# Token-tile seams around the expert stages, and another order of the first expert loads

**Profiler page.** One profiled execution on the slowest core, in us unless ns is written; L12 is line 12 of the kernel. 1 busy time (PEld: TensorE's weight loads), 2 busy tenths in 40 slices (PEclk: granted clock), 3 DMA queues, 4 the chain that ended last, 5 costly groups with the idle time before them and its releaser, 6 DMA issues.

```text
span 1115.2 us, 12362 instructions
## 1 busy us (share of the span) xinstructions
PE 987.7 (89%) x5076; PEld 582.9 (52%) x5076; DVE 460.5 (41%) x1007; ACT 236.8 (21%) x454; POOL 37.3 (3%) x34
## 2 busy tenths in 40 slices
PE   5897789857799999997999899899997899999884
PEld 4743368723543333334998766566666443333231
DVE  4344268432412222225668738833454312222114
ACT  2122133201000000003535445413241000000001
POOL 1011133010000000000000000000000000000000
PEclk9988889968699999998999999989997899999998
DMA  8431220005799999996474214324547499999992
GB/s 326 176 127 75 76 76 1 1 0 211 320 429 426 428 428 425 429 427 265 160 294 152 105 64 157 129 92 166 195 160 327 169 430 426 429 427 428 427 428 101
DMA packets 20894, 276.33 MB, mean 248 GB/s; under 512 B 2400, under 2 KB 2528, under 8 KB 3680
## 3 DMA queue, kind: packets, MB, share of 16 engines
q1 hardware_dynamic: 20544, 273.44, 59.8%
q10 hardware_dynamic: 288, 2.02, 0.4%
HBM read 274.40 MB, written 1.05 MB: 247 GB/s over the span
## 4 chain that ended last, share of the span: by engine, by line
PE 58%; issue 24%; DVE 9%; DMA 4%; ACT 3%; POOL 1%; SPq 0%; ACTq 0%; POOLq 0%; DVEq 0%
PE bank L992 9%; PE bank L596 8%; PE bank L1180 5%; PE bank L1008 4%; PE bank L633 3%; PE bank L634 3%; PE bank L635 3%; DMA more_slots<-in_w_dn 3%; PE bank L608 3%; PE bank L827 1%; DVE mixers L1671 1%; PE bank L583 1%; PE bank L843 1%; DVE mixers L1675 1%; DVE weight_rest L1671 1%
## 5 line engine op out<-in xcount | busy, mean ns | idle before, releaser
L992 PE MATMUL bank<-more_slots,experts 128*64 128x512 f32 x544 | 123.7, 597 | 1.4 <-DMA more_slots<-in_w_gu 0.8
L992 PE MATMUL bank<-weight_ring,experts 128*64 128x512 f32 x480 | 108.6, 597 | 5.8 <-DMA weight_ring<-in_w_gu 5.4
L1671 DVE TENSOR_TENSOR weight_rest<-weight_ring,w_hi 128x1024 fp32r<-128x1024 f32 (+1 forms) x72 | 83.7, 1193 | 63.1 <-ACT w_hi L1508 62.9
L596 PE MATMUL bank<-weight_ring,mixers 128*128 128x512 f32 (+1 forms) x224 | 95.2, 585 | 2.9 <-DVE mixers L1671 2.9
L1671 DVE TENSOR_TENSOR resid<-resid,bank 128x512 f32<-128x512 f32 x72 | 48.2, 683 | 106.8 <-PE bank L1026 71.3
L1508 ACT ACTIVATE w_hi<-weight_ring 128x1024 fp32r<-128x1024 f32 (+1 forms) x72 | 71.5, 1032 | 46.9 <-DMA weight_ring<-in_w_in 17.8
L633 PE MATMUL bank<-w_hi,x_lo 128*128 128x512 f32 (+1 forms) x176 | 71.6, 407 | 5.9 <-issue 5.8
L1464 ACT ACTIVATE yg_hi<-bank 128x512 fp32r<-128x512 f32 x32 | 18.8, 595 | 270.3 <-PE bank L1008 270.3
L1671 DVE TENSOR_TENSOR experts<-bank,consts 128x512 f32<-128x512 f32 (+1 forms) x34 | 22.6, 664 | 129.8 <-PE bank L965 121.7
L1008 PE MATMUL bank<-more_slots,experts 128*64 128x512 f32 x320 | 73.1, 598 | 2.4 <-DMA more_slots<-in_w_dn 2.4
L992 PEld LDWEIGHTS bank<-more_slots,experts 128*64 128x64 f32 x544 | 36.9, 137 | 67.1 <-issue 65.2
(11 more groups left out here) (293 smaller groups left out, 1428.5 us busy)
## 6 DMA issues: line engine op xcount, KB each, us to landing
more_slots<-in_w_gu SPq DMA_DIRECT2D x34, 2048.0 KB, 21.4
weight_ring<-in_w_gu SPq DMA_DIRECT2D x30, 2048.0 KB, 22.4
more_slots<-in_w_dn SPq DMA_DIRECT2D x20, 2048.0 KB, 27.6
weight_ring<-in_w_dn SPq DMA_DIRECT2D x12, 2048.0 KB, 17.7
weight_ring<-in_w_mg SPq DMA_DIRECT2D x8, 2048.0 KB, 7.7
weight_ring<-in_w_in SPq DMA_DIRECT2D x6, 2048.0 KB, 10.2
weight_ring<-in_w_in_a SPq DMA_DIRECT2D x5, 2048.0 KB, 8.0
weight_ring<-in_w_out SPq DMA_DIRECT2D x4, 2048.0 KB, 7.9
```

The lines of the kernel that those rows point to most:

```text
L596: t = e.matmul(f.ap[:, 0:width], xT[:, k, i * P:(i + 1) * P], w[:, k, 0:width], start=k == 0, stop=k == KD - 1)
L992: t = e.matmul(f.ap[H64[y], :], xg[:, 4 * h + d, 64 * y:64 * y + 64], w[:, y, d, :], start=h == 0 and d == 0, stop=h == 1 and d == 3)
L1671: return e.tensor_tensor(o, a, b, op)
```

**Starting point.**

- time, median of 3 runs: 1115.9 us (1115.73 to 1117.36)
- profiled execution: time, span: 1116.96 us, 1115.2 us
- TensorE matmuls busy: 987.7 us (89% of the span)
- VectorE, ScalarE, GpSimd busy: 460.5, 236.8, 37.3 us
- HBM read: 274.40 MB, 247 GB/s over the span
- mean granted TensorE clock: 0.941 of full

**Computes.**

```python
def first_block(...):
    ...
    x = x + mixed @ w_out[l]
    xn = rms_norm(x, ffn_norm[l])
    x = x + hierarchical_moe(xn, ...)

def hierarchical_moe(xn, w_gr, b_gr, w_er, b_er, w_gate, w_up, w_down):
    g_logits = (xt @ w_gr + b_gr).astype(jnp.float32)          # 4 groups
    p_g = jax.nn.softmax(g_logits, axis=-1)
    g_idx = jnp.argmax(g_logits, axis=-1)
    p_sel = p_g[rows, g_idx]
    e_logits = (xt @ w_er + b_er)...[rows, g_idx]              # 4 experts of the group
    top_v, top_i = lax.top_k(e_logits, TOP_K_IN_GROUP)         # 2 of them
    wts = jax.nn.softmax(top_v, axis=-1) * p_sel[:, None]
    ...
    for e in range(N_EXPERTS):
        hdn = jax.nn.silu(xt @ w_gate[e]) * (xt @ w_up[e])
        y = y + gate[:, e:e + 1] * (hdn @ w_down[e])

def reference(...):
    x = first_block(...)
    return second_block(x, ...)   # hybrid mixer, the same kind of experts, a last rms_norm
```

**Modification.**

- The output projection's last product is interleaved with router work: as soon as a part of the residual is complete its unscaled rows are turned, and the router runs on the first token tile beside the projection of the second. The 1/rms factor is put on the logits afterwards. The router's product now has the weights stationary and four quarters of partitions, which one more matmul with `quarters` sums.
- Norms (before the experts, before the second mixers, and the last) are done per token tile, as is the store of the output.
- The best of four is chosen by ranks (how many are larger, or equal and earlier) in place of maximum, comparison and priority.
- The first seven expert loads of a stage go to slots in another order. Two or three of the slots beyond the ring are filled from a point at the start of the output projection (`early`), the others after it; `mixT` moves to the arena's end, away from them. Later loads follow the same cycle of seven.
- The last pair's results come ahead of all of its scatters; the register loads of the top count (`value_load`) move to the last pair.

```diff
@@ -167,13 +167,20 @@
     return order
 
 
+def first_slots(tag, at):
+
+
+    r = [(at + k) % NSLOT for k in range(NSLOT)]
+    return [r[0], 3, 4, 5, r[1], r[2], 6] if tag == "_1" else [r[0], 3, 4, r[1], r[2], 5, 6]
+
+
 def load_plan():
 
     plan = []
     for tag, mixers in (("_1", MIX1_LOADS), ("_2", MIX2_LOADS)):
         plan += [(name, k % NSLOT) for k, name in enumerate(mixers)]
-        plan += [(name, (len(mixers) + k) % NSLOT if k < NSLOT else k % (NSLOT + NMORE))
-                 for k, name in enumerate(expert_loads(tag))]
+        slots = first_slots(tag, len(mixers))
+        plan += [(name, slots[k % (NSLOT + NMORE)]) for k, name in enumerate(expert_loads(tag))]
     return plan
...
-    for p in range(PAIRS + 2):
+    for p in range(PAIRS + 1):
         g, q = p // 2 + 1, 2 * (p % 2)
...
+    for j in range(2):
+        add("result", PAIRS - 1, j)
+    for i in range(NT):
+        for j in range(2):
+            add("scatter", PAIRS - 1, j, i)
+    for i in range(NT):
+        for j in range(2):
+            add("scattered", PAIRS - 1, j, i)
...
@@ -648,7 +669,11 @@
                             e.matmul(f.ap, x2_lo[:, k, rows], wh[:, j, :], start=k == 0, stop=False)
                             e.matmul(f.ap, x2_hi[:, k, rows], wh[:, j, :], start=False, stop=False)
                             t = e.matmul(f.ap, x2_hi[:, k, rows], wl[:, j, :], start=False, stop=k == KD - 1)
+                        if i == 1 and c < 3:
+                            route_beside("_2", c)
                     t.then_inc(f.full, 1)
+                    if i == 0:
+                        route_beside("_2", None)
...
-            for j in range(2):
-                project_tokens(f"out{j}", mixT)
-
-
-            def route(tag, m, router):
-                e.wait_ge(normed.sem, normed.at("moe" + tag))
-                turn_rows("xT" + tag, m.xn, KD)
-                f = bank[("xT" + tag, 6)]
-                e.wait_ge(f.free, f.turn)
-                f = claim("logits" + tag)
-                rt = router.rearrange("p (k n) -> p k n", k=KD)
-                for i in range(NT):
-                    for k in range(KD):
-                        t = e.matmul(f.ap[:, i * 20:(i + 1) * 20], m.xT[:, k, i * P:(i + 1) * P], rt[:, k, :],
-                                     start=k == 0, stop=k == KD - 1)
+            def turn_for_router(tag, m, i, h):
+
+                added = bank[(OUT_OF[tag][h], i)]
+                e.wait_ge(added.free, added.turn)
+                f = claim(("xT" + tag, i, h))
+                for d in range(4):
+                    t = e.transpose(f.ap[:, d * P:(d + 1) * P], resid[:, i, (4 * h + d) * P:(4 * h + d + 1) * P], ident)
                 t.then_inc(f.full, 1)
-                e.wait_ge(route_v.sem, route_v.at("mask" + tag))
+
+            def router_parts(tag, m, i):
+
+                for h in range(2):
+                    e.wait_ge(bank[("xT" + tag, i, h)].free, bank[("xT" + tag, i, h)].turn)
+                f = claim(("router" + tag, i))
+                rt = C("router" if tag == "_1" else "router_2").rearrange("p (k n) -> p k n", k=KD)
+                for k in range(KD):
+                    t = e.matmul(f.ap[32 * (k % 4):32 * (k % 4) + 32, 0:P], rt[:, k, :], m.xT[:, k, i * P:(i + 1) * P],
+                                 start=k < 4, stop=k >= 4)
+                t.then_inc(f.full, 1)
+
+            def router_sum(tag, m, i):
+                e.wait_ge(bank[("router" + tag, i)].free, bank[("router" + tag, i)].turn)
+                f = claim(("logits" + tag, i))
+                e.matmul(f.ap[:, 0:20], m.part[:, i, :], C("quarters"), start=True, stop=True).then_inc(f.full, 1)
+
+            def route_beside(tag, c):
+
+                m = main[tag].m
+                if c is None:
+                    turn_for_router(tag, m, 0, 0)
+                    turn_for_router(tag, m, 1, 0)
+                elif c == 0:
+                    turn_for_router(tag, m, 0, 1)
+                elif c == 1:
+                    router_parts(tag, m, 0)
+                elif c == 2:
+                    router_sum(tag, m, 0)
+
+            project_tokens("out0", mixT)
+            w = load.slot("out1").rearrange("p (k n) -> p k n", n=512)
+            arrived("out1")
+            for i in range(NT):
+                f = claim(("out1", i))
+                for k in range(KD):
+                    t = e.matmul(f.ap, mixT[:, k, i * P:(i + 1) * P], w[:, k, :], start=k == 0, stop=k == KD - 1)
+                    if i == 1 and k % 2 and k < KD - 1:
+                        route_beside("_1", k // 2)
+                t.then_inc(f.full, 1)
+                if i == 0:
+                    route_beside("_1", None)
+            released["out1"] = (f.full, f.filled)
+
+            def route(tag, m):
+                turn_for_router(tag, m, 1, 1)
+                router_parts(tag, m, 1)
+                router_sum(tag, m, 1)
                 f = claim("places" + tag)
-                for i in range(NT):
-                    if i:
-                        e.matmul(f.ap[:, 16 * i:16 * i + 16], C("ones"), m.mask[:, 0, :], start=True, stop=False)
-                    e.matmul(f.ap[:, 16 * i:16 * i + 16], C("before"), m.mask[:, i, :], start=i == 0, stop=True)
-                for i in range(NT):
-                    t = e.matmul(f.ap[:, 32:48], C("ones"), m.mask[:, i, :], start=i == 0, stop=i == NT - 1)
-                t.then_inc(f.full, 1)
+                e.wait_ge(route_v.sem, route_v.at("mask0" + tag))
+                e.matmul(f.ap[:, 0:16], C("before"), m.mask[:, 0, :], start=True, stop=False)
+                e.matmul(f.ap[:, 16:32], C("ones"), m.mask[:, 0, :], start=False, stop=False)
+                e.matmul(f.ap[:, 32:48], C("ones"), m.mask[:, 0, :], start=False, stop=False)
+                e.wait_ge(route_v.sem, route_v.at("mask1" + tag))
+                e.matmul(f.ap[:, 16:32], C("before"), m.mask[:, 1, :], start=False, stop=False)
+                e.matmul(f.ap[:, 32:48], C("ones"), m.mask[:, 1, :], start=False, stop=True).then_inc(f.full, 1)
 
...
+                            if p == PAIRS - 1:
+                                e.wait_ge(counted.sem, counted.at(x.tag))
+                                top = e.value_load(m.top_i[0:1, 0:1])
                         f = claim("scattered", p, j, i)
...
-                route(tag, main[tag].m, router)
-                e.wait_ge(counted.sem, counted.at(tag))
-                top = e.value_load(main[tag].m.top_i[0:1, 0:1])
-                experts(main[tag])
+            def moe(tag):
+                route(tag, main[tag].m)
+                top = experts(main[tag])
                 with e.If(top > CAP):
...
-                e.wait_ge(last.free, last.turn)
+            def route(tag, m, dst, src, there):
+                for i in range(NT):
+                    added = bank[(OUT_OF[tag][1], i)]
+                    e.wait_ge(added.free, added.turn)
+                    tile_square("moe" + tag, i, m.xn, m.stat)
+                    f = read(bank[("router" + tag, i)])
+                    e.activation(m.part[:, i, :], f.ap[:, 0:P], ACT.Copy).then_inc(f.free, 1)
+                    e.wait_ge(root.sem, root.at(f"moe{tag}{i}"))
+                    e.activation(m.xn_hi[:, i, :], resid[:, i, :], ACT.Copy, scale=m.stat[:, NT + i:NT + i + 1]).then_inc(
+                        route_a.sem, route_a.give(f"xn_hi{i}{tag}"))
                 e.dma_start(dst, src).then_inc(there, 16)
-                rows_square("moe" + tag, resid, m.xn, m.stat)
-                e.wait_ge(normed.sem, normed.at("moe" + tag))
-                e.activation(m.xn_hi, m.xn, ACT.Copy).then_inc(route_a.sem, route_a.give("xn_hi" + tag))
                 e.wait_ge(route_v.sem, route_v.at("group_gap" + tag))
                 e.activation(m.gd, m.gd, ACT.Exp).then_inc(route_a.sem, route_a.give("group_exp" + tag))
                 e.wait_ge(route_v.sem, route_v.at("expert_gap" + tag))
-                e.activation(m.m2, m.m2, ACT.Exp).then_inc(route_a.sem, route_a.give("expert_exp" + tag))
+                e.activation(m.gap, m.gap, ACT.Exp).then_inc(route_a.sem, route_a.give("expert_exp" + tag))
...
-                norm_rows("moe" + tag, resid, m.xn, m.stat)
-                to_channels("xT" + tag, m.xT, KD, gain)
-                e.wait_ge(route_a.sem, route_a.at("xn_hi" + tag))
-                tt(m.xn_lo, m.xn, f32(m.xn_hi), ALU.subtract).then_inc(route_v.sem, route_v.give("xn_lo" + tag))
-                f = read(bank["logits" + tag])
-                tt(m.lg, f.ap[:, 0:40].rearrange("p (i n) -> p i n", i=NT),
-                   router_b.unsqueeze(1).to_broadcast([P, NT, 20]), ALU.add).then_inc(f.free, 1)
-                e.wait_ge(f.free, f.turn)
-                gl = m.lg[:, :, 0:4]
-                el = m.lg[:, :, 4:20].rearrange("p i (g e) -> p i g e", g=4)
-                first_best(gl, m.goh, m.gmax, m.best[0])
```

(195 more changed lines are left out.)

113 lines of the change are left out of this document (61 added, 52 removed).

**Estimate beforehand.** Seams were bounded by waits from engine to engine, the expert stage afterwards almost equally by TensorE and the weight stream. Terms 18 + 6 + 4 + 1.5 - 1.5 = 28 us gave 1088 us, range 1078 to 1098.

**Outcome.** Faster: a run takes 3.6% less time than it did.

| | before | after |
|---|---|---|
| time, median | 1116.63 us (4 runs) | 1076.38 us (4 runs, 1071.84 to 1080.07) |
| ratio, 95% interval | 1 | 0.9638 (0.9597 to 0.9678) |
| profiled execution: time, span | 1116.96, 1115.2 us | 1075.04, 1072.9 us |
| TensorE matmuls busy | 987.7 us (89%) | 973.6 us (91%) |
| mean granted TensorE clock | 0.941 | 0.954 |

The account below looks back on a forecast made before the run.

Parts of the forecast that it names:

- the size of a seam: Both seams from output projection to first expert product: a net gain of 9 us each, 18 in all.
- the sum of 28: Whole kernel: 18 + 6 + 4 + 1.5 - 1.5 = 28 us saved, so 1088 us.
- What TensorE pays inside the projection: Ahead of the seam: 12 of 16 turns, half of the router and a small sum cost about 4.5 us.
- What stays behind the last sum: Seam: last residual sum, four turns, router half, ranks, mask, places, selection; 10 to 11 us in place of 24.3.
- the first tile's work goes beside the projection: Output projection: the first tile's norm, turn and router run beside it, for a net 9 us per seam.
- That the weight stream moves with the seams: Expert stages: gains hold only if the stream moves; it does, the eighth load going out 3.7 us behind the first product's start.
- The wait for the third product: Second experts: the eighth load's lag falls from 10.6 to 3.7 us, returning most of 6.9: 6 us.
- The end: Kernel's end: the 2.29 us full-width multiply merges with the scaling and one tile's work hides behind the other's: 4 us.
- What was taken back: Stalls on interleaved turns and the moved register loads cost 1.5 us.
- The entry of the second mixers: The seam into the second mixers gives 1.5 us.
- strongest way to a slower kernel: Second mixers' second and third loads land late, some 10 us each, plus TensorE waits in the projection: 1120 us; slower 0.02.

**Why the prediction was wrong in its size.**

**The main cause.** The time fell by 40 us. Of the 42 us between the profiled spans, 29 are the net gain of the two seams between an output projection and the first expert product (13.8, and 17.3 less 2.3 that the second projection grew by), and they are there because the chain from the last residual sum to the gather, the first product that collects the experts' tokens, shrank from 24.3 to 8.3 us in the first seam and from 26.0 to 8.1 in the second. Most of that is a shorter chain, not overlap: with the first tile's router work put back behind the projection the chain was 13.4 us, the first seam with its projection took 51.0 us where the kernel before took 61.6 and the changed one 47.8, and the kernel took 1083.6 us against 1076.4. Some 8 us more come from the second experts, where the order of the slots made a load wait for the third product and no longer does (7 us with that order alone put back), and 4 from the end.

**The step that failed: the size of a seam.** The prediction took 9 us net for each of two seams; the traces have 13.8 for the first and 15.0 for the second. That is 11 of the 14 us by which the sum of 28 falls short of the 42 between the traces. The term had two parts, and both costs were put too high from the rows of before:

- What TensorE pays inside the projection: 4.5 us were taken, 2.3 measured (the first projection up to its last sum grew from 30.2 to 32.5 us). The price of the turns (transposes of 128 columns) was read from a row in which 16 took 3.43 us, at a granted clock of 0.56. Where they stand now, inside the projection, the clock is 1.00, and there 8 turns took 1.04 us and 4 more 0.60. A duration of a stretch near the lower of the two levels (1.2 GHz) was used for work that moves into a stretch at the higher (2.4 GHz). That is 0.9 of the 2.2 us; the rest is half of the router and the small sum, for which the sum leaves 1.9 us and which took 0.65 and 0.29.
- What stays behind the last sum: 10 to 11 us were estimated, 8.3 measured. The links were named rightly, but the estimate had no price for each. What the trace has for them: sum 0.7, turn 1.5, router 1.8, choice 2.1, places 1.2, selection 1.0 us. The low half of the second tile's rows (`xn_lo`, 1.28 us on VectorE from 274.27 us on) is hardly a link: it ends 0.1 us behind TensorE's count of the places.

The second seam was taken to be as long as the first, as it is the same code; its chain was 1.7 us longer before, and about as long after.

**The step that held for another reason.** The prediction said that the first tile's work goes beside the projection, and so made overlap the source. The runs say that this overlap is worth about 3 us net in each seam once the chain is short (7 us in all, 1083.6 against 1076.4), and the shorter chain 11. What the overlap would give on the old chain was not run. By the links of the traces, the largest that went is the norm: before, no row could be turned until squares, root and scaling were done, 5.9 us; now raw rows are turned and the factor goes onto the 20 logits, and the link is 0.7 us. Next are the router with its wait (5.4 to 1.8), the turn, of which one quarter is left (4.6 to 1.5), and the choice (4.6 to 2.1). No run puts the norm, the turn or the choice back alone, so their shares are read and not shown by experiment. The router's new form by itself is not among the causes: with the product back in its old form, on the same turned rows, the kernel took 1075.3 us and the chain 8.5 us. The new form's 16 products for the four quarters take 0.64 us together where the old form takes 1.93, and then a copy and a summing product use up most of the difference. The Trainium skill's page "TensorEngine Tiling (Array Packing)", section "Performance Considerations", warns that after such a speedup the copy out of PSUM may become the bottleneck; the trace agrees, with 1.75 us from start to use against 2.04.

**That the weight stream moves with the seams**, which the prediction gave as the condition of every gain, was right. But it saw the cause in the eighth load following the first product, and that alone does not do it: the early fill does, and the sum had no term for it. With the seams short and the loads as before the kernel took 1096.3 us, 20 more; with the new order but nothing filled early 1104.4 us, 28 more, and the expert stages took 228 us each in place of 213, although the eighth load still went out 3.7 us behind the first product of the first experts. It landed 26.2 us behind that product where the changed kernel has 12.1, and the stage stayed that much late to its end. A stage's 48 loads of 4.9 us come to 235 us, TensorE's work to 213. With nothing filled early the trace has 238.6 us from the first of the 47 loads behind the projection to the last landing and 5 us of work behind it, so by estimate the stream needs a start of some 30 us for a stage of 213; it had 15.5, and the stage was 15 us longer. Before, the long seam gave the start by itself: with the new order and the early fill alone, in the old kernel, the first experts gained nothing (214.3 us against 214.2). The two parts are worth 20 us (all but the loads, from 1116.0 to 1096.3) and 6 (loads alone, from 1116.6 to 1110.4), together 40. The page "DMA: Bandwidth & Descriptors" of the Trainium skill, section "Where 436 GB/s comes from", names 435 GB/s as the ceiling of the on-chip side and about 358, half of a stack's 716, as what binds a load from HBM; the traces of this kernel, which runs on one core, agree with the first, at 428 GB/s over 223.84 us on end with the seams short and the loads as before, and not with the second.

**The wait for the third product** was right in place and near in size. In the second experts the eighth load shared its slot with the third, and so waited for the third product; 6 us were taken for it, 7.8 measured between the traces. With the old order of slots put back alone, from the eighth load on, the second experts took 220.2 us for 213.2, which is 7.0 of the 7.8, and the kernel 8.2 us more.

**The end**, the last norm by tiles and its store, was right: 4 us forecast, 4.1 measured. **What was taken back**, 1.5 us for stalls on the turns and for the moved register loads, does not show: the growth of the projection, stalls and all, is the 2.3 us above, and the two expert stages, with the register loads now in their last pair, took 213.1 and 213.2 us.

**The entry of the second mixers** was forecast to give 1.5 us and in the trace lost 2: from the last expert product to the end of the second projection it is 4.1 us more, and only 2.3 of that are the router work. The norm by tiles won 0.9 us, and then TensorE came back later to its full clock. The view by stretches, the five and the four microseconds at the same distance from the last expert product, before and then after:

```profile
521.90:526.90 5.00, 3.36 (x18) 3.37 (x19) 3.40 (x6) 2.21 (x6) 0.13 (x1) 0.55 0.01 3
526.90:530.90 4.00, 4.00 (x33) 4.00 (x33) 3.97 (x11) 4.00 (x8) 0.00 (x0) 1.00 0.00 0
```

```profile
504.75:509.75 5.00, 3.65 (x16) 3.28 (x17) 2.17 (x5) 1.86 (x5) 0.00 (x0) 0.50 0.06 25
509.75:513.75 4.00, 3.97 (x17) 4.00 (x18) 4.00 (x9) 3.57 (x8) 0.00 (x0) 0.51 0.00 0
```

Both come out of an idle stretch near the lower level; before, the clock was full from 526.9 us on, 13 us behind the last product, and after it was still 0.51 up to 17 us behind it. From the first turn of this stage to its first freed slot it took 12.5 us in place of 9.6, most of it at the lower clock. Of the six kernels with this new code, five had 0.50 to 0.65 at that distance and one, with nothing filled early, 1.00; both kernels with the old code had 1.00. So the delay mostly comes with the change; what decides it stays open. The mechanism that the prediction named as its strongest way to a slower kernel, two late loads of the second mixers, did not bind: they went out at 492.55 and 496.80 us, and the only wait for a load at the entry of that stage is one of 6.1 us by ScalarE, which was 6.0 before.

**What to carry to other kernels.**

List the chain between two busy stages link by link and ask of each link whether it must stand there; a factor per row that commutes with the product behind it (here 1/rms with the router) took 5.2 us out of the chain by the trace, and running half of the work elsewhere was worth 3 us net. When a seam ahead of a stage fed by a long weight stream gets shorter, move the stream's start too, or the gain comes back as waits at the stage's end: compare the stage's bytes over the stream's rate with its compute; the difference, plus what crosses beside the loads and the work behind the last one, is the head start that it needs (22 us by the loads alone here, some 30 in the trace). Price work in the clock of the place that it moves to, not of the row that it is read from.

**What the runs showed of the hardware.**

- GpSimd's power of one column took 0.55 us with VectorE idle and 1.53 us while VectorE ran an operation of two operands from on-chip memory, in the same seam of the kernel after (GpSimd's spans are rough in this view):

```profile
262.95 0.55 POOL L2553 TENSOR_TENSOR experts<-experts,neg_half 128x1 f32<-128x1 f32 x1 [31.83 <-DVE experts L1766]
...
270.44 1.28 DVE L1769 SCALAR_TENSOR_TENSOR xn_lo<-resid,experts,xn_hi 128x1024 fp32r<-128x1024 f32 x1
...
270.61 1.53 POOL L2553 TENSOR_TENSOR experts<-experts,neg_half 128x1 f32<-128x1 f32 x1 [7.10 <-DVE experts L1766]
```

  The second waits until VectorE's operation (270.44 to 271.72) is over and ends 0.42 us behind it. The Trainium skill's page "SBUF — State Buffer", section "SBUF: two separate sides", calls the ports that VectorE and GpSimd share an exclusive lock and not a split of bandwidth; the trace agrees, in both seams and in the last norm (1.51 us there). In the second seam VectorE then waits 0.44 us for this root before it ranks the second tile.
